# Output gates through memory, layer ends and norms in another order: a two-layer hybrid mixer with 64 experts on one Trainium2 core

### What does this kernel compute?

```
mod = silu(c) @ w_mod + b_mod            # 6 x 1024 values: shift, scale, gate for each half
hx  = rms_norm(x, g_mix) * (1 + sc1) + sh1
ys  = four branches of hx @ w_in         # mLSTM, latent attention, pooling, short convolution
x   = x + gt1 * (sum_i sigmoid(hx @ w_gate[i] + b_gate[i]) * (ys[i] @ w_branch[i])) @ w_out
h2  = rms_norm(x, g_ffn) * (1 + sc2) + sh2
f   = sum over the 6 best of 64 experts of weight * (silu(h2 @ w1) * (h2 @ w3)) @ w2  + shared expert
x   = x + gt2 * f
```

### Which lines change?

1. **Gates.** The spreading by identity, ones and copies goes away. In `merge`, after the second branch step, TensorE transposes the gate columns to 8 rows of 128 (`gate_rows`, four transposes in layer 0, two in layer 1), ScalarE copies them after its third sigmoid, and GpSimd writes them to `gt_rows` in memory, waits, and reads each gate back to all partitions: `gt1` at once, into B, and `gt2` when the last branch matmul is done, into Y.
2. **Square sums.** In `output_projection` each tile's square sum follows its last `add_gated`; the gains are taken ahead. At the end of layer 0, ScalarE takes the sums (Square, with accumulation) as each tile of `res` is ready. The square root's table is loaded by a small activation ahead of the waits.
3. **Start.** Square sums and row scaling of the first norm stand ahead of the modulation values, which use other banks and A instead of Y.
4. **Branches.** GpSimd waits for the last scatter after the branches, not ahead of them.
5. **Next weights held.** SyncE waits for the loads of `f_rows` before it starts the next layer's `w_in`.
6. **End tile by tile.** `res_t` is told for each tile; in layer 1 each tile of `out` is stored when it is ready.
7. **Row numbers.** They are made after the fifth of eight half tiles of the shared expert in layer 0, and after the last of four in layer 1.

```diff
@@ SyncE, at the top of a layer
+                if layer:
+                    for t in range(TOUT[layer - 1]):
+                        sp.wait_ge(*comb_in[t].at(layer - 1, 16 * ACCS))
@@ TensorE, merge and output_projection
+                        if j == 0 and c == 1:
+                            gate_rows(layer)
+            def gate_rows(layer):
+                pe.wait_ge(fillv_ok, len(LATER_MOD))
+                for g, m in enumerate((M_GT1, M_GT2)):
+                    for s in range(len(row_groups(layer))):
+                        last = nc.tensor.transpose(bank[4][0:8, (2 * g + s) * P:(2 * g + s + 1) * P],
+                                                   mods[layer][:, m:m + 8, s], ident)
+                last.then_inc(gtr_p.sem, 1)
-                            mm(bank[4 + n % 2][:, :], ones, dgm, start=True, stop=True).then_inc(gb_p.sem, 1)
@@ VectorE, output_projection and shared expert
-                            v.tensor_tensor(dgm.rearrange("p (k t) -> p k t", k=4), ident.unsqueeze(1).broadcast_to([P, 4, P]),
-                                            col.broadcast_to([P, 4, P]), ALU.mult).then_inc(gdg_ok.sem, 1)
-                dve.wait_ge(*gb_ok.at(layer, n))
+                dve.wait_ge(*gt1_in.at(layer, 16))
...
+                        if half == 1:
+                            squares(layer, 1, t)
...
+                dve.wait_ge(*gt2_in.at(layer, 16))
...
+                        if e == 2 * tiles - (3 if layer == 0 else 0):
+                            first_rows(layer)
@@ VectorE, the layers
-            first_modulation()
             dve.wait_ge(in_res, 32)
+            for t in range(NT):
+                squares(0, 0, t)
+            norm_rows(0, 0)
+            first_modulation()
@@ ScalarE, the next layer's first norm
+                root_table()
+                if layer and which == 0:
+                    for t in range(tiles):
+                        act.wait_ge(*res_t.at(layer - 1, t + 1))
+                        fn(comb[0][:, t], res[:, t, :], ACT.Square, accum_out=stat[:, t:t + 1]).then_inc(sq_a.sem, 1)
@@ GpSimd, gates and layer end
+                pool.wait_ge(*gtr_ok.at(layer, 1))
+                pool.dma_start(gt_rows[2 * layer:2 * layer + 2, 0:rows * D].rearrange("g (s k n) -> k g s n", s=rows, n=P),
+                               gt_k[:, :, 0:rows, :]).then_inc(gt_out.sem, 16)
+                pool.wait_ge(*gt_out.at(layer, 16))
+                for g, done in enumerate((gt1_in, gt2_in)):
+                    if g == 1:
+                        pool.wait_ge(*mbr_p.at(layer, 32))
+                    pool.dma_start(gt_b[g][:, 0:rows, :].rearrange("p s d -> p (s d)"),
+                                   gt_rows[2 * layer + g:2 * layer + g + 1, 0:rows * D].broadcast_to([P, rows * D])
+                                   ).then_inc(done.sem, 16)
...
-                for e in range(NE - ACCS, NE):
-                    pool.wait_ge(*added(layer, e))
...
+                pool.wait_ge(*added(layer, NE - 1))
                 pool.memset(pool_mark, 0.0).then_inc(moe_done.sem, 1)
```

132 lines of the change are left out of this document (66 added, 66 removed).

### Where does the old version spend its time?

How to read it: one execution, slowest core, us unless ns; L and a number is a source line. 1 busy time by engine, 2 the same in 40 slices (tenths; PEclk the granted TensorE clock), 3 DMA queues, 4 the chain that set the end, 5 groups by cost and what they waited for, 6 DMA issues and landing times.

```text
span 2597.3 us, 27604 instructions
## 1 busy us (share of the span) xinstructions
PE 2145.9 (83%) x10759; PEld 1221.7 (47%) x10759; DVE 655.2 (25%) x1512; ACT 361.6 (14%) x877; POOL 383.9 (15%) x319
## 2 busy tenths in 40 slices
PE   3998789999888898788888839778996888888884
PEld 1444444444344444444444417457854544444442
DVE  2165442111234211111111135532124111111111
ACT  1111120000100111111111102121111111111110
POOL 0000000000004122222222200000002232232231
PEclk8999889999888899899999969858997999898997
DMA  8123852222213499999999742202453799999995
GB/s 313 49 84 110 308 211 81 81 81 69 97 49 116 171 360 370 365 353 359 357 352 379 285 159 90 81 1 81 142 193 132 292 392 383 377 386 382 375 381 175
DMA packets 198062, 585.91 MB, mean 226 GB/s; under 512 B 29019, under 2 KB 36009, under 8 KB 197549
## 3 DMA queue, kind: packets, MB, share of 16 engines
q1 hardware_dynamic: 162720, 531.92, 53.3%
q0 software_dynamic: 32480, 41.99, 6.7%
q10 hardware_dynamic: 2732, 10.23, 1.0%
HBM read 577.39 MB, written 46.04 MB: 240 GB/s over the span
## 4 chain that ended last, share of the span: by engine, by line
PE 58%; DMA 29%; DVE 8%; issue 2%; SPq 2%; ACT 1%; POOL 0%; POOLq 0%; DVEq 0%; ACTq 0%
DMA ring<-in_moe_w 24%; PE bank L921 13%; PE bank L689 8%; PE bank L1037 7%; PE bank L1032 5%; PE bank L951 3%; PE bank L925 3%; PE bank L1060 3%; DMA f_rows<-A 2%; PE bank L619 2%; PE bank L1055 2%; PE bank L1024 2%; DMA ring<-in_w_mod 1%; PE bank L998 1%; SPq L511 1%
## 5 line engine op out<-in xcount | busy, mean ns | idle before, releaser
L1037 PE MATMUL bank<-ring,B 128*64 128x256 f32 x3488 | 464.2, 426 | 156.1 <-DMA ring<-in_moe_w 155.2
L1037 PEld LDWEIGHTS bank<-ring,B 128*64 128x64 f32 x3488 | 270.9, 153 | 325.2 <-DMA ring<-in_moe_w 175.2
L921 PE MATMUL bank<-hT,ring 128*128 128x512 f32 (+1 forms) x1024 | 345.1, 490 | 9.2 <-DVE A L1562 9.2
L2119 POOL DMA_INDIRECT f_rows<-A x128 | 203.1, 1587 | 815.7 <-DMA f_rows<-A 494.1
L921 PEld LDWEIGHTS bank<-hT,ring 128*128 128x128 f32 x1024 | 196.5, 192 | 147.1 <-issue 133.5
L1706 DVE TENSOR_TENSOR B<-bank,B 128x128 f32<-128x128 f32 (+1 forms) x128 | 39.8, 311 | 794.5 <-ACT B L2019 794.5
L689 PE MATMUL bank<-hT,ring 128*128 128x512 f32 (+1 forms) x608 | 223.5, 521 | 2.3 <-DVE hT L1215 2.3
L1060 PE MATMUL bank<-ring,B 128*64 128x256 f32 x1744 | 212.2, 385 | 1.0 <-ACT B L2027 1.0
L2149 POOL DMA_DIRECT2D h_rows<-B x6 | 3.2, 541 | 1242.7 <-ACT B L2011 1242.7
L1032 PE MATMUL bank<-ring,B 128*128 128x512 f32 x304 | 145.1, 633 | 25.1 <-DMA ring<-in_moe_w 24.0
L689 PEld LDWEIGHTS bank<-hT,ring 128*128 128x128 f32 x608 | 115.7, 192 | 104.5 <-issue 96.5
(11 more groups left out here) (294 smaller groups left out, 1810.9 us busy)
## 6 DMA issues: line engine op xcount, KB each, us to landing
ring<-in_moe_w SPq DMA_DIRECT2D x384, 1024.0 KB
ring<-in_w_mod SPq DMA_DIRECT2D x16, 3072.0 KB
ring<-in_w_gate SPq DMA_DIRECT2D x16, 2048.0 KB
ring<-in_w_in SPq DMA_DIRECT2D x4, 3072.0 KB
ring<-in_w_branch SPq DMA_DIRECT2D x16, 512.0 KB
ring<-in_w_out SPq DMA_DIRECT2D x4, 2048.0 KB
ring<-in_moe_ws SPq DMA_DIRECT2D x6, 1024.0 KB
ring<-in_w_in SPq DMA_DIRECT2D x2, 2752.0 KB
```

Of the source, the lines that this page charges most:

```text
L921: last = mm(bank[c % 2][:, 0:size], wg[:, k, c * P:(c + 1) * P], hT[:, k, 0:size], start=(k == 0), stop=(k == KD - 1))
L1037: last = mm(bank[2][64 * j:64 * j + 64, 0:256].rearrange("p (i f) -> p i f", i=2), xT[:, at:at + 64], w13[:, :, k, j * P:(j + 1) * P], sta ...
L2119: pool.indirect_dma_start(out=rows_of(f_rows[acc], layer, form), out_offset=bass.IndirectOffsetOnAxis(ap=rows, axis=0), in_=ysb[:, slot, 0 ...
```

### How fast was the old version?

| | us |
|---|---|
| median of 3 runs | 2598.36 (2594.55 to 2603.24) |
| the profiled execution, its own time | 2599.09 |
| its span, from the first to the last instruction | 2597.3 |
| TensorE busy | 2145.9 (83%) |
| VectorE busy | 655.2 (25%) |
| ScalarE busy | 361.6 (14%) |
| GpSimd busy | 383.9 (15%) |
| chain that ended last: TensorE 58%, DMA 29%, VectorE 8%, issue 2% | |

### Faster or slower?

New time over old: 0.9692, so faster.

The changed kernel took 2519.51 us in the median of four runs (2515.92 to 2522.11). The kernel before took 2599.63 in four runs on the same chip (2594.55 to 2603.24). The ratio is 0.9692, with a 95% interval of 0.9671 to 0.9714: 80.1 us less, where the prediction had 74.4. The forecast of 2525 lies 5.5 us too high, inside its range. So the gain is known to some 4 us only, and 74.4 lies between the two measurements.

What follows compares the result with a forecast made beforehand. No one engine bounds the whole; gains lie in short stages between long ones. 22.3 + 11.0 + 5.0 + 9.6 + 8.9 + 14.2 + 3.4 = 74.4 us off 2599.1 gave 2525, range 2513 to 2541.

Steps and rivals of the forecast that it cites:

- Gates: Merge end to output projection: the gate chain's waits go and the projection starts faster, 22.3 us in layer 0, 11.0 in layer 1.
- Square sums: After the output projection: three of four sums leave the path in layer 0 (3.65 us), one of two in layer 1 (1.35).
- Start: Kernel start: TensorE's wait for the first norm's rows goes, 8.6 us, plus 1.0 of clock (bounds 0 to 3), 9.6 together.
- Row numbers: Layer 0, ahead of the experts: first gather issued earlier and landing faster, 7.9 us, plus 1.0 of clock, 8.9 together.
- the whole 1.4 of the two equations: Output projection's one-time slow beginning, from both layers' times: 1.4 us by the skill's clock rule; the forecast took 1.1 per layer.
- End of layer 0: Last scatter to layer 1's start on TensorE: faster scatter and f_rows load, earlier branches, ScalarE sums; 14.2 us gained.
- the bound that I named in brackets (1500.4): End of layer 0: branches end at 1500.4 if they can start with the scatter, instead of the 1502.0 taken.
- The end: End of layer 1: 2.1 us from earlier branches and 1.3 from storing in halves, 3.4 together.
- A: Rival: the experts' weight stream eats the 8.9 us gained ahead of it, giving 2534 us; chance 0.10.
- B: Rival: with fewer pauses the clock gives all or more, every stage behind one starting at 2.4 GHz, about 2517 us; chance 0.12.
- C: Rival: held loads or the gate read-back come late, the first projection waiting 3.4 us, giving 2530 or so; chance 0.06.
- D: Rival: slower than before, as the experts' weight stream slows; at an 8% lower rate 2621 us; chance 0.03.

Runs made afterwards that it cites:

- second five: Five more runs of the changed kernel, unedited, beside the kernel before (2596.51 us): 2523.10 us, ratio 0.9717.

### Why was the prediction right, and where it was off?

**Gates.** 22.3 and 11.0 forecast, 22.3 and 11.1 in the first trace, 22.5 and 11.4 when undone. The waits of 21.7 and 10.2 went, and the projections gained 0.6 and 0.9 where I had taken 1.1; the whole 1.4 of the two equations, which the prediction names for the rule that it cites from the Trainium skill, was reached in neither. The added transposes, taken at 0.5 and 0.3, cost nothing that shows. Two small errors that cancel: that the number came out to the tenth is luck, the mechanism is not.

**Square sums.** 3.65 and 1.35 forecast, 3.7 and 1.4 in the first trace. The router behind them lost 1.8 us in it, to the clock; the kernels that share the code show 11.85 or 13.8, so this is a draw too. One row was misread: the read of a sum at 759.72 that the prediction takes for the last is the third's. The last is at 760.87, half a us ahead of the reciprocal. The tail that I took over to layer 1's start, 1.6 less 0.9, so was 0.7 where the rows have 0.5, which moves nothing here.

**Start.** 8.6 of waiting forecast, 8.8 in the first trace, 8.7 when undone. The whole stage gained 11.6 by the means, 2.0 more than the 9.6. The term that was mis-sized is the clock, 1.0 with a bound of 3: between the last modulation transposes and the first copy lie 27.13 us before and 14.88 or 16.58 in the changed kernels, of which 1.8 is the turns and 1.7 the 16 matmuls where they ran at full clock. That the kernel before had them at 8.80 rests on one trace.

**Row numbers.** 8.9 forecast, 10.8 in the first trace and 12.0 when undone. The wait was 7.9 against 8.3 measured; the term that was mis-sized is the clock again, 1.0 against 2.4 to 3.8: 1.0 was enough for the transposes (0.75), and the 16 matmuls behind them came on top (1.7 in the first trace, 3.0 when undone).

**End of layer 0.** 14.2 forecast, 17.4 by the means, the largest miss. The step that failed is the branches: they begin with the scatter's issue and not at its end (the read of the count at 1444.41, the issue at 1444.63). The mark came 5.0 us behind the issue where I had 6.9; the bound that I named in brackets (1500.4) and did not take was the right one, 1.9 us. The tile landed in 3.3 us instead of 3.1 (-0.2), and from there to TensorE it went as reckoned, to 0.2 us. Then the clock, for which I had no term here: the first 16 projection matmuls took 7.11 where they took 8.80 (1.7), while the turns ahead of them, of which some had been at the higher level before, were all at the lower one (-0.8). That makes 17.0 in the first trace; the other 0.4 are the spread of D. The changed kernels had 7.11 here in every trace but the one with ones ahead of the turns alone; before there is one trace. The held weights cost nothing, as forecast: the projection's bracket names "issue", no load.

**Layer 1.** 12.35 forecast for the gates and sums, 12.5 by the rows, 11.4 by the stage's means, whose spread in the changed kernels is 4.6. **The end** 3.4 forecast, 4.1 measured: the branches gave 2.6 (mark 3.5 us behind the issue; 6.2 with the wait) where I had 2.1, the store 1.4 where I had 1.3. Here the branches are shorter and end first; the mark waits for the scatter, which lands after 3.46 us.

**The rivals.** A, the experts give back what is gained ahead: not seen; stage C gained what the parts ahead of it gained. B, the clock gives more: this is the direction in which the first four runs left the forecast, 5.5 us by the sum of stages. Its time, 2517, was nearer to 2519.5 than the forecast was, though not to the 2523.10 of the second five. Of it the start, the first expert and the projection of layer 1 came as it said; the norms gave nothing, and 2.4 us of what was missing were no clock but the branches. C and D: no late load; the weight stream ran as before. D's reason, that runs differ by that stream's rate, does not hold either: the stages that vary most are S and B, ahead of the experts.

### What carries over to other kernels?

A chain between engines at a stage's end was worth its full length here each time, and it is read from two rows, the end of one long stage and the start of the next. The clock is part of such a chain: price not only the wait but also the first matmuls behind it, at both levels that the trace shows. Where TensorE works in short turns, try filling the turns as well as the wait ahead of them. Before explaining 2 or 3 us in a stretch that nothing edits, look at the same stretch in other executions of the same code.

### What did the runs show of the hardware?

- TensorE can be busy without a gap and still run at the lower clock for 13.8 us (64 matmuls of 128x64, granted 0.51); the same ones took 7.33 us at 1.00 when the turns before them were filled. In layer 1 it was 7.06 and 3.76 us for 32, and 4.76 with work ahead of the turns alone.
- The same busy pattern was granted different clocks in different executions: 3.75 of 7 us busy, 1.00 in one and 0.80 in another, with 3.3 us between them at the stage's end. At the start, the same 16 matmuls behind the same turns took 7.11 us in nine executions and 8.80 in three.
- GpSimd runs on while its scatter is still under way: the branches behind it began with the issue (1444.41 against 1444.63) and ended 5.0 us later, and the scatter landed under them after 3.66 us. Beside 7 MB of weight loads the same scatter took 7.6 us.
- A store of 1 MB took 4.0 us from issue to landing, one of 0.5 MB 2.6 us.
